# Third attention group: its product with the weights moved from VectorE to GpSimd

## Chip, cores and metric

The kernel runs on one core of a Trainium2 chip. The metric is the device time of one execution in microseconds (us), as the median of several runs. The engines are named as the profile names them: PE is TensorE, DVE is VectorE, ACT is ScalarE, POOL is GpSimd, SP is SyncE.

## What is computed

One encoder layer on two sequences (1024 and 512 tokens, width 1024): three groups of dilated window attention, a Hyena long convolution with FFT-like tables, gates, one output projection and two RMS norms. The piece that the change touches joins the three attention groups. Cut to that, the reference is:

```python
for g, (window, dilation) in enumerate(ATTN_GROUPS):
    o_g, lse_g = _dilated_window_attention(q[:, :, g], k[:, :, g], v[:, :, g], ...)
    outs.append(o_g)
    lses.append(lse_g)
wts = jax.nn.softmax(jnp.stack(lses), axis=0)
attn = jnp.einsum('gbsh,gbshd->bshd', wts, jnp.stack(outs)).reshape(b, s, ATTN_WIDTH)
attn_branch = jnp.einsum('bse,ed->bsd', attn * jax.nn.silu(gate_a), w_br_a)
...
merged = jax.nn.sigmoid(g_a) * attn_branch + jax.nn.sigmoid(g_h) * hy_branch
out = jnp.einsum('bsd,de->bse', merged, w_out)
return x + _rms_norm(out, post_g)
```

## The kernel before

The program is written engine by engine: each engine has one list of instructions in a fixed order, and semaphores tie the lists together. There is no scheduler; what stands first in a list runs first, and an engine that waits holds up all that stands behind it.

The stages follow each other: projections of the Hyena input, the attention (its results go to a buffer `og` in memory, by group and token), the long convolution (12 items), and then the stage that the change touches, which joins the attention groups (from about 1997 to 2117 us of the span), followed by the gates, the branches and the output.

The joining stage has NT = 12 iterations t, one for each 128 tokens:

- POOL loads the three groups' results of iteration t into one of two buffers (`load_og`, L1118, 792 KB). The load for t is issued once iteration t-2 has counted `g_cmb` up, in the loop at L1151.
- DVE takes the minimum over the groups (L2322, L2324), subtracts (L2326, counts `g_sc`), waits for ACT's exponential (L1767, `g_exp`), normalises the weights (L2328 to L2336, counts `g_sc` again), multiplies group 0 into `acc` and group 1 into `tmp` (L2342, 128x512 each), adds them (L2349), multiplies group 2 into `tmp` (L2342 again) and adds it (L2353, counts `g_cmb`).
- PE transposes the sum (L1515, waits for `g_cmb`), between tiles of gate projections (L1193), and DVE multiplies the transposed tile of the iteration before with its gate (`gate`, L2275).
- Between iterations DVE prepares weight blocks and scales: `w_split` (L790 to L811) and `w_max` (L767) after iterations 2 and 5, `span_max` (L2283, L2285) after 4 and 8, `b_power` (L790 to L2292) and `span_lo` (L2296) later. `w_max` and `span_max` each need a maximum over the partitions, which POOL makes with a PARTITION_ALL_REDUCE: `w_allmax` (L774) once before the loop and after the loads of t = 4 and t = 7, `b_allmax` (L1148) after the loads of t = 6 and t = 10 and after the loop. In this stage POOL runs nothing but these reductions and the issues of loads.

Earlier in the program POOL does run TENSOR_TENSOR instructions: `early_sums` (L1012, L1013), `sums` (L1070, L1071), `combine_long` (L1099 to L1104) and `combine_wide` (L1113, L1114). Wherever POOL's list goes from one of the two kinds of instruction to the other, the built program has an instruction of its own ahead of the new kind; the listing of the program calls it ISA, without operands, and the trace MODIFY_POOL_CONFIG.

The core of the iteration on DVE:

```python
weighted(acc, 0)
weighted(tmp, 1)
settle()
chain(dve.tensor_tensor(acc, acc, tmp, ALU.add))
settle()
weighted(tmp, 2)
settle()
dve.tensor_tensor(acc, acc, tmp, ALU.add).then_inc(S["g_cmb"], 1)
```

`settle` waits for DVE's own earlier results.

Of the kernel before, what the change touches and what calls it, by code (L numbers as in the profile page):

```python
# [21 lines left out]
ALU = mybir.AluOpType  # L22
# [4 lines left out]
P = 128  # L27
# [4 lines left out]
NT = T // P  # L32
BANK = 512
HD = 64
# [3 lines left out]
AW = HEADS * HD  # L38
HW = AW // 2
HH = HEADS // 2  # L40
# [201 lines left out]
def build(nc, ins, cst, y_p, y_s):  # L242
# [8 lines left out]
    with ExitStack() as ctx:  # L251
        def sem(name):
            return ctx.enter_context(nc.semaphore(name))

        ARENA = 53200
        mem = ctx.enter_context(nc.sbuf_tensor("mem", [P, ARENA], F32))
# [30 lines left out]
        def halves(a, n, m):  # L287

            return a.bitcast(FP16).rearrange("p (h n m) -> p h n m", h=2, n=n)
# [105 lines left out]
        def hg16(a, n):  # L395
# [4 lines left out]
        ogt = [mem[:, MERGED + i * 6 * OW:MERGED + (i + 1) * 6 * OW].rearrange("p (g a c) -> p g a c", g=3, a=2) for i in range(2)]  # L400
        GSC = MERGED + 12 * OW
        wts = [mem[:, GSC + 64 * i:GSC + 64 * i + 64] for i in range(2)]
        cmb = [mem[:, GSC + 128 + 2 * AW * i:GSC + 128 + 2 * AW * (i + 1)].rearrange("p (a c) -> p a c", a=2) for i in range(2)]

        m16 = halves(mem[:, BASE:BASE + KD * T], KD, T)
        gpost = mem[:, OUT:OUT + D]
# [11 lines left out]
            root_seed g_scale rows_T cols_ok fcols_ok pads_ok n_sq n_mean n_root n_rstd n_scaled n_T n_evA n_evD  # L418
            hn_saved u_ready u_evac u_mid u_tap u_conv h_mm h_arg h_sin b_mm b_rows b_stored b_copied a_ready a_evac
            a_score a_biased a_max a_prob a_pT a_ptcopied a_ov a_oevac f_gen f_gen_used f_ge f_bf f_pq f_r f_im f_y f_post  # L420
            ld_hx ld_ftab ld_itab g_cmb g_sc g_exp m_mul b_maxed b_alled b_scaled b_hi b_lo h_hi h_lo m_acc o_sq o_root o_r o_y""".split()
        S = {n: sem(n) for n in names}
        ld_x = [sem(f"ld_x{i}") for i in range(6)]
        uc_out = [sem(f"uc_out{i}") for i in range(3)]
# [59 lines left out]
        def unit(N):  # L484

            H, n = N // STEPS, N % STEPS
            return H, H // 2, n // 2, n % 2
# [18 lines left out]
        def chans(i):  # L506

            s, q, o = ITEMS[i]
            n = 4 if s else 2
            return n * q, n  # L510
# [168 lines left out]
        def m_wait(eng, n):  # L679
            eng.wait_ge(m_done[n % 8], n // 8 + 1)  # L680
# [89 lines left out]
        def w_allmax(pool, b):  # L770
            pool.wait_ge(S["w_amax"], b + 1)
            if b >= 3:
                pool.wait_ge(S["w_scale"], b - 2)
            pool.partition_all_reduce(amax_all[b % 3], amax[b % 3], P, bass.bass_isa.ReduceOp.max).then_inc(S["w_all"], 1)  # L774
# [216 lines left out]
        def _(pool):  # L991
# [85 lines left out]
            for N in range(NSTEP + 2):  # L1077
# [5 lines left out]
                if N >= 3 and N % 2 == 1:  # L1083
                    H, g, t, _ = unit(N - 2)
# [5 lines left out]
                    a = TOK0[seq] + P * tt // per + r * (P * tt % per)  # L1090
# [26 lines left out]
            def load_og(t):  # L1117
                pool.dma_start(ogt[t % 2], og_d[:, P * t:P * t + P, :, :].rearrange("g p a c -> p g a c")).then_inc(ld_og[t % 2], 16)  # L1118

            for i in range(NI):  # L1120
# [13 lines left out]
                if o == 1:  # L1134
# [6 lines left out]
                    c, nch = chans(i)  # L1141
# [4 lines left out]
            def b_allmax(n):  # L1146
                pool.wait_ge(S["b_maxed"], n + 1)
                pool.partition_all_reduce(b_all_max[n % 3], b_amax[n % 3], P, bass.bass_isa.ReduceOp.max).then_inc(S["b_alled"], 1)  # L1148

            w_allmax(pool, M0 + 2)  # L1150
            for t in range(2, NT):  # L1151
                pool.wait_ge(S["g_cmb"], t - 1)
                load_og(t)
                if t in (4, 7):
                    w_allmax(pool, M0 + 3 + (t - 4) // 3)
                if t in (6, 10):
                    b_allmax((t - 6) // 4)
# [694 lines left out]
        def _(dve):  # L1852
            steps = [0]

            def chain(op):

                op.then_inc(S["dve_steps"], 1)
                steps[0] += 1

            def settle():  # L1860
                dve.wait_ge(S["dve_steps"], steps[0])
# [452 lines left out]
            for t in range(NT):  # L2314
                o, w = ogt[t % 2], wts[t % 2]
                acc, tmp = cmb[t % 2][:, 0, :], cmb[t % 2][:, 1, :]
                nm, den = o[:, :, :, HW:HW + HH], o[:, :, :, HW + HH:OW]
                low, total = (w[:, c:c + 8].rearrange("p (a h) -> p a h", a=2) for c in (0, 56))
                e, ed = (w[:, c:c + 24].rearrange("p (g a h) -> p g a h", g=3, a=2) for c in (8, 32))
                dve.wait_ge(ld_og[t % 2], 16 * (t // 2 + 1))  # L2320

                chain(dve.tensor_tensor(low, nm[:, 0], nm[:, 1], ALU.min))  # L2322
                settle()
                chain(dve.tensor_tensor(low, low, nm[:, 2], ALU.min))  # L2324
                settle()
                dve.tensor_tensor(e, low.unsqueeze(1).to_broadcast([P, 3, 2, HH]), nm, ALU.subtract).then_inc(S["g_sc"], 1)  # L2326
                dve.wait_ge(S["g_exp"], t + 1)
                chain(dve.tensor_tensor(ed, e, den, ALU.mult))  # L2328
                settle()
                chain(dve.tensor_tensor(total, ed[:, 0], ed[:, 1], ALU.add))  # L2330
                settle()
                chain(dve.tensor_tensor(total, total, ed[:, 2], ALU.add))
                settle()
                chain(dve.reciprocal(total, total))
                settle()
                dve.tensor_tensor(e, e, total.unsqueeze(1).to_broadcast([P, 3, 2, HH]), ALU.mult).then_inc(S["g_sc"], 1)  # L2336
                dve.wait_ge(S["g_sc"], 2 * t + 2)
                if t >= 2:
                    m_wait(dve, POS["T", t - 2, 0])

                def weighted(dst, g):
                    chain(dve.tensor_tensor(dst.rearrange("p (a h c) -> p a h c", a=2, h=HH),  # L2342
                                            o[:, g, :, 0:HW].rearrange("p a (h c) -> p a h c", h=HH),
                                            e[:, g].unsqueeze(3).to_broadcast([P, 2, HH, HD]), ALU.mult))

                weighted(acc, 0)
                weighted(tmp, 1)
                settle()
                chain(dve.tensor_tensor(acc, acc, tmp, ALU.add))  # L2349
                settle()  # L2350
                weighted(tmp, 2)
                settle()
                dve.tensor_tensor(acc, acc, tmp, ALU.add).then_inc(S["g_cmb"], 1)  # L2353
                if t >= 1:
                    gate(t - 1)
                if t == 2:
                    w_split(dve, chain, settle, M0 + 2)
                    w_max(dve, M0 + 3)
                if t in (4, 8):
                    span_max(t // 4 - 1)  # L2360
                if t in (5, 9):
                    b_power((t - 5) // 4)
                if t == 5:
                    w_split(dve, chain, settle, M0 + 3)
                    w_max(dve, M0 + 4)
                if t in (6, 10):
                    span_lo((t - 6) // 4)
# [9 lines left out]
            for ns, n in enumerate(GATES):  # L2377
# [16 lines left out]
                if N_A <= ns < N_H:  # L2394
# [4 lines left out]
                    h = hg_tile(x)  # L2399
# [13 lines left out]
                c = slice(BANK * s, BANK * s + BANK)  # L2413
# [39 lines left out]
            for t in range(NT):  # L2453
                a = 4 * (t % 2)
# [52 lines left out]
```

## Time and profile before

| what | value |
|---|---|
| median of 3 runs | 2799.41 us (2797.25 to 2803.05) |
| the profiled execution's own time | 2802.28 us |
| its span, first to last instruction | 2800.5 us |
| PE busy | 2643.6 us, 94% of the span |
| DVE busy | 1514.9 us, 54% |
| ACT busy | 843.1 us, 30% |
| POOL busy | 433.9 us, 15% |
| mean granted TensorE clock | 0.979 |

The page gives busy shares over the whole span, and those are means over stages with different limits. For one stage the trace is asked for that stretch alone: the waits (who waited for whom), the timeline of one engine (start, duration, line, operation, in brackets the idle time ahead of the instruction and what ended it), and one line's instructions (shortest, median and longest duration).

### The profile page before, as it was taken

How to read it: one execution, taken by the hardware profiler on the slowest of the kernel's cores; microseconds unless marked ns; L12 is line 12 of the kernel's file. 1: busy time of each engine (PE TensorE's matmuls, PEld its weight loads, DVE VectorE, ACT ScalarE, POOL GpSimd, SP SyncE). 2: the span in 40 equal slices, each digit the busy share in tenths (PEclk: the TensorE clock that was granted, in tenths of full speed). 3: DMA queues.
4: the chain of work that ended last, by engine and by line, in shares of the span. 5: the costliest groups of instructions: out<-in, count | busy, mean ns of one | idle time of the engine just before them, and what ended most of it. 6: DMA issues, size and time to landing. Idle time of an engine off the chain costs nothing.

```text
span 2800.5 us, 34518 instructions
## 1 busy us (share of the span) xinstructions
PE 2643.6 (94%) x13660; PEld 1527.7 (55%) x13660; DVE 1514.9 (54%) x2152; ACT 843.1 (30%) x1707; POOL 433.9 (15%) x531
## 2 busy tenths in 40 slices
PE   6999899999999999999999998699978999999897
PEld 3444334476767676666565564355533444444486
DVE  5746574132333232224999999488783334533443
ACT  5322223233334344344222231122442112311232
POOL 0113230000000000001433444334100000000000
PEclk9999999999999999999999999899999999999999
DMA  5626662100101011023212421212622120100122
GB/s 209 244 88 262 229 251 80 64 24 28 54 28 54 28 50 49 18 76 124 106 76 105 178 78 68 79 50 70 218 89 90 56 80 16 45 31 31 53 81 86
DMA packets 104265, 255.04 MB, mean 91 GB/s; under 512 B 5419, under 2 KB 75287, under 8 KB 99624
## 3 DMA queue, kind: packets, MB, share of 16 engines
q1 hardware_dynamic: 86472, 144.41, 15.6%
q0 software_dynamic: 17488, 102.11, 9.4%
q10 hardware_dynamic: 144, 6.29, 0.7%
q8 instruction: 110, 1.80, 0.3%
q14 instruction: 51, 0.42, 0.0%
HBM read 170.91 MB, written 88.17 MB: 93 GB/s over the span
## 4 chain that ended last, share of the span: by engine, by line
PE 33%; DVE 10%; issue 4%; ACT 1%; POOL 1%; DMA 1%; SPq 0%; DVEq 0%; ACTq 0%; POOLq 0%
PE ps L1193 22%; PE ps L1390 6%; PE ps L1449 4%; DVE mem L2147 3%; DMA mem<-c_dec 1%; DVE mem L2342 1%; ACT mem L786 1%; DVE mem L767 1%; PE ps L1467 0%; DVE mem L2157 0%; DVE mem L2305 0%; POOL mem L1114 0%; ACT mem L1779 0%; DVE mem L2145 0%; DVE mem L2144 0%
## 5 line engine op out<-in xcount | busy, mean ns | idle before, releaser
L1193 PE MATMUL ps<-mem 128*128 128x512 f16 (+1 forms) x9312 | 1747.4, 348 | 33.2 <-DVE mem L2444 8.0
L1193 PEld LDWEIGHTS ps<-mem 128*128 128x128 f16 x9312 | 928.9, 102 | 817.8 <-issue 76.0
L1390 PE MATMUL ps<-mem 128*128 128x512 f32 (+1 forms) x1104 | 430.2, 545 | 17.8 <-DVE mem L2147 9.9
L1390 PEld LDWEIGHTS ps<-mem 128*128 128x128 f32 x1104 | 209.4, 192 | 230.4 <-issue 209.1
L2024 DVE TENSOR_TENSOR mem<-ps,mem 128x512 f32<-128x512 f32 (+2 forms) x144 | 79.8, 554 | 441.2 <-PE ps L1323 412.3
L786 ACT ACTIVATE mem<-mem 128x2048 f16<-128x2048 f32 (+1 forms) x56 | 108.6, 1940 | 380.9 <-DVE mem L804 372.7
L1673 ACT ACTIVATE mem<-ps 128x512 f32<-128x512 f32 (+1 forms) x144 | 72.5, 503 | 415.8 <-PE ps L1336 415.8
L811 DVE SCALAR_TENSOR_TENSOR mem<-mem 128x2048 f16<-128x2048 f32 (+1 forms) x56 | 127.3, 2273 | 129.9 <-ACT mem L786 129.9
L1449 PE MATMUL ps<-mem 128*128 128x256 f32 x768 | 169.0, 379 | 0.0
L1449 PEld LDWEIGHTS ps<-mem 128*128 128x128 f32 x768 | 145.1, 190 | 20.1 <-issue 1.0
L774 POOL PARTITION_ALL_REDUCE mem<-mem x56 | 29.6, 529 | 740.9 <-DVE mem L767 722.6
L2147 DVE TENSOR_TENSOR mem<-ps,mem 128x1024 f32<-128x1024 f32 x112 | 129.4, 1213 | 8.1 <-PE ps L1390 7.6
L1665 ACT ACTIVATE mem<-mem 128x256 f32<-128x256 f32 (+1 forms) x288 | 129.5, 455 | 13.2 <-DVE mem L2030 12.9
L1091 POOL DMA_DIRECT2D s_og<-mem x72 | 39.4, 547 | 572.9 <-ACT mem L1681 572.9
L767 DVE TENSOR_REDUCE mem<-mem 128x1 f32<-128x2048 f32 (+1 forms) x56 | 123.3, 2203 | 4.7 <-DMA mem<-in_w_in 4.7
L1823 ACT ACTIVATE mem<-ps,mem 128x512 f32<-128x512 f32 x69 | 46.1, 683 | 245.7 <-PE ps L1193 245.7
L1351 PE MATMUL ps<-mem 128*128 128x64 f32 x896 | 117.4, 269 | 0.0
L1351 PEld LDWEIGHTS ps<-mem 128*128 128x128 f32 x896 | 113.1, 194 | 0.0
L1099 POOL TENSOR_TENSOR mem<-mem 128x1024 f32<-128x1024 f32 x32 | 75.6, 2362 | 139.8 <-DVE mem L2147 139.7
L1744 ACT ACTIVATE mem<-ps 128x512 f32<-128x512 f32 x96 | 56.7, 597 | 117.2 <-PE ps L1449 111.6
L1579 ACT ACTIVATE mem<-ps,mem 128x512 f32<-128x512 f32 x72 | 47.6, 682 | 145.2 <-PE ps L1193 145.2
L1654 ACT ACTIVATE mem<-ps,mem 128x512 f32<-128x512 f32 x110 | 74.9, 682 | 49.7 <-PE ps L1193 49.7
(190 smaller groups left out, 2240.6 us busy)
## 6 DMA issues: line engine op xcount, KB each, us to landing
mem<-in_w_in SPq DMA_DIRECT2D x44, 1024.0 KB, 5.2
s_uc<-mem POOLq DMA_DIRECT2D x24, 768.5 KB, 4.0
mem<-s_uc SPq DMA_DIRECT2D x18, 1024.0 KB, 9.5
s_taps<-mem POOLq DMA_DIRECT2D x8, 2048.0 KB, 7.7
s_even<-mem POOLq DMA_DIRECT2D x8, 2048.0 KB, 8.2
mem<-s_taps SPq DMA_DIRECT2D x8, 2048.0 KB
mem<-s_even SPq DMA_DIRECT2D x8, 2048.0 KB, 8.7
s_og<-mem POOLq DMA_DIRECT2D x72, 132.0 KB, 2.0
```

The lines of the kernel that those rows point to most:

```text
L767: dve.tensor_reduce(amax[b % 3], raw_of(b).rearrange("p k c -> p (k c)"), AX.X, ALU.max, apply_absolute_value=True).then_inc(S["w_amax"], 1)
L786: act.activation(w_place(b)[:, 0, 0:chunks(b)], raw_of(b), ACT.Copy, scale=wscale[b % 3]).then_inc(S["w_hi"], 1)
L811: dve.scalar_tensor_tensor(w[:, 1], raw_of(b), wscale[b % 3], w[:, 0], ALU.mult, ALU.subtract).then_inc(S["w_lo"], 1)
L1099: nc.gpsimd.tensor_tensor(yf[:, 2 * p:2 * p + 2, :].rearrange("p b c -> p (b c)"), pr[:, 0:4 * FQ], pr[:, 4 * FQ:8 * FQ], ALU.add).then_in ...
L1193: mm = pe.matmul(out, lhs(a, k), rhs(b, k), start=(k == 0 and x == 0), stop=(k == kc - 1 and x == 2))
L1351: mm = pe.matmul(ps[:, 6 + t % 2, c], pt[N % 2][:, x, P * b:P * b + P], vt[H % 2][:, vi, c], start=(b == 0), stop=(b == len(vs) - 1))
L1390: mm = pe.matmul(out, ftab[:, P * tab:P * tab + P], a[:, comp, :], start=(x == 0), stop=(x == len(terms) - 1))
L1449: mm = pe.matmul(ps[:, fbank(u), FQ * lane + oc:FQ * lane + oc + w], yf[:, 2 * p + b, FQ * im + c:FQ * im + c + P], itab[:, col:col + w], ...
L1654: act.activation(dst, src, ACT.Copy, scale=descale[b]).then_inc(S["a_evac"], 1)
L1665: act.activation(pr[N % 2][:, x, 0:kw], lg[N % 2][:, x, 0:kw], ACT.Exp, bias=o[:, c:c + 1], accum_out=o[:, c + HH:c + HH + 1]).then_inc(S[ ...
L2024: dve.tensor_tensor(l[:, :, c0:c1], ps[:, 2 + N % 2, :].rearrange("p (x c) -> p x c", x=2)[:, :, c0:c1], bias, ALU.add).then_inc(S["a_bias ...
L2147: op = dve.tensor_tensor(o.rearrange("p k a c -> p (k a) c"), z.unsqueeze(1).to_broadcast([P, 4, FQ]), k.rearrange("p k a c -> p (k a) c") ...
```

## The change

POOL gets a new step `weighted_third(t)`: it waits for the second count of `g_sc` of iteration t, multiplies group 2 with its weights into a buffer of its own (`third`, two of them in turn, in words of the arena that nothing else uses in this stage) and counts a new semaphore `g_third`. In POOL's list it stands ahead of each load, and the loop runs two iterations longer without loads. On DVE the second L2342 instruction and one `settle` go, and the last addition waits for `g_third` and reads `third`.

```diff
@@ -401,6 +401,7 @@
         GSC = MERGED + 12 * OW
         wts = [mem[:, GSC + 64 * i:GSC + 64 * i + 64] for i in range(2)]
         cmb = [mem[:, GSC + 128 + 2 * AW * i:GSC + 128 + 2 * AW * (i + 1)].rearrange("p (a c) -> p a c", a=2) for i in range(2)]
+        third = [mem[:, GSC + 128 + 4 * AW + AW * i:GSC + 128 + 4 * AW + AW * (i + 1)] for i in range(2)]
 
         m16 = halves(mem[:, BASE:BASE + KD * T], KD, T)
         gpost = mem[:, OUT:OUT + D]
@@ -418,7 +419,7 @@
             root_seed g_scale rows_T cols_ok fcols_ok pads_ok n_sq n_mean n_root n_rstd n_scaled n_T n_evA n_evD
             hn_saved u_ready u_evac u_mid u_tap u_conv h_mm h_arg h_sin b_mm b_rows b_stored b_copied a_ready a_evac
             a_score a_biased a_max a_prob a_pT a_ptcopied a_ov a_oevac f_gen f_gen_used f_ge f_bf f_pq f_r f_im f_y f_post
-            ld_hx ld_ftab ld_itab g_cmb g_sc g_exp m_mul b_maxed b_alled b_scaled b_hi b_lo h_hi h_lo m_acc o_sq o_root o_r o_y""".split()
+            ld_hx ld_ftab ld_itab g_cmb g_third g_sc g_exp m_mul b_maxed b_alled b_scaled b_hi b_lo h_hi h_lo m_acc o_sq o_root o_r o_y""".split()
         S = {n: sem(n) for n in names}
         ld_x = [sem(f"ld_x{i}") for i in range(6)]
         uc_out = [sem(f"uc_out{i}") for i in range(3)]
@@ -1148,7 +1149,19 @@
                 pool.partition_all_reduce(b_all_max[n % 3], b_amax[n % 3], P, bass.bass_isa.ReduceOp.max).then_inc(S["b_alled"], 1)
 
             w_allmax(pool, M0 + 2)
-            for t in range(2, NT):
+            def weighted_third(t):
+                pool.wait_ge(S["g_sc"], 2 * t + 2)
+                if t >= 2:
+                    pool.wait_ge(S["g_cmb"], t - 1)
+                e = wts[t % 2][:, 8:32].rearrange("p (g a h) -> p g a h", g=3, a=2)
+                nc.gpsimd.tensor_tensor(third[t % 2].rearrange("p (a h c) -> p a h c", a=2, h=HH),
+                                        ogt[t % 2][:, 2, :, 0:HW].rearrange("p a (h c) -> p a h c", h=HH),
+                                        e[:, 2].unsqueeze(3).to_broadcast([P, 2, HH, HD]), ALU.mult).then_inc(S["g_third"], 1)
+
+            for t in range(2, NT + 2):
+                weighted_third(t - 2)
+                if t >= NT:
+                    continue
                 pool.wait_ge(S["g_cmb"], t - 1)
                 load_og(t)
                 if t in (4, 7):
@@ -2348,9 +2361,8 @@
                 settle()
                 chain(dve.tensor_tensor(acc, acc, tmp, ALU.add))
                 settle()
-                weighted(tmp, 2)
-                settle()
-                dve.tensor_tensor(acc, acc, tmp, ALU.add).then_inc(S["g_cmb"], 1)
+                dve.wait_ge(S["g_third"], t + 1)
+                dve.tensor_tensor(acc, acc, third[t % 2], ALU.add).then_inc(S["g_cmb"], 1)
                 if t >= 1:
                     gate(t - 1)
                 if t == 2:
```

POOL's list from the loads of t = 2 to 4 to the load of t = 7, in the program before (L1118 is `load_og`, L774 `w_allmax`, L1148 `b_allmax`; the two reductions are called ISA here, with an operand):

```order
L1118 DMA mem<-s_og 128x3x528 [waits g_cmb] x3
L774 ISA mem<-mem 128x1 [waits w_scale,w_amax]
L1118 DMA mem<-s_og 128x3x528 [waits g_cmb] x2
L1148 ISA mem<-mem 128x1 [waits b_maxed]
L1118 DMA mem<-s_og 128x3x528 [waits g_cmb]
```

In the changed program, from the multiplication of t = 2 to the load of t = 5 (lines count one higher, and L1157 is the new multiplication):

```order
L1157 TENSOR_TENSOR mem<-mem 128x512 [waits g_cmb,g_sc]
L1119 DMA mem<-s_og 128x3x528 [waits g_cmb]
L775 ISA
L775 ISA mem<-mem 128x1 [waits w_scale,w_amax]
L1157 ISA
L1157 TENSOR_TENSOR mem<-mem 128x512 [waits g_cmb,g_sc]
L1119 DMA mem<-s_og 128x3x528 [waits g_cmb]
```

Between two loads POOL's list now holds the multiplication of the iteration before last and, around the reduction, two rows that are ISA alone. Those rows, without operands, are new: in this stage the program before has none of them, the changed one has ten (five ahead of a multiplication, for t = 0, 3, 5, 6 and 9, and five ahead of a reduction, the last one behind t = 11).

DVE in iteration t = 4, from the normalised weights (L2336) to the last addition, before:

```order
L2336 TENSOR_TENSOR mem<-mem 128x24
L2342 TENSOR_TENSOR mem<-mem 128x512 x2
L2349 TENSOR_TENSOR mem<-mem 128x512
L2342 TENSOR_TENSOR mem<-mem 128x512
L2353 TENSOR_TENSOR mem<-mem 128x512
```

and in the changed program, with the waits:

```order
L2349 TENSOR_TENSOR mem<-mem 128x24 [waits dve_steps]
L2355 TENSOR_TENSOR mem<-mem 128x512 [waits g_sc]
L2355 TENSOR_TENSOR mem<-mem 128x512
L2362 TENSOR_TENSOR mem<-mem 128x512 [waits dve_steps]
L2365 TENSOR_TENSOR mem<-mem 128x512 [waits g_third,dve_steps]
```

One multiplication has gone from DVE's list, and the last addition (L2353 before, L2365 now) has a second wait, for POOL.

## Rows read from the trace of the kernel before

**Rows 1.** Waits from 1990 to 2105 us: total us, times, longest.

```profile
POOL mem L1118 <- DVE mem L2353: 56.5, 10, 7.6
PE ps L1515 <- DVE mem L2353: 17.2, 6, 5.9
```

**Rows 2.** Timeline of PE at the end of the stage: start, duration us.

```profile
2110.84 4.45 PE L1193 MATMUL ps<-mem 128*128 128x512 f16 x12 [4.19 <-DVE mem L2296]
```

**Rows 3.** Timeline of DVE: L2353 of iterations 2 to 9, and what triggers a reduction.

```profile
2016.40 0.69 DVE L2353 TENSOR_TENSOR mem<-mem 128x512 f32<-128x512 f32 x1
...
2028.54 0.69 DVE L2353 TENSOR_TENSOR mem<-mem 128x512 f32<-128x512 f32 x1
...
2033.73 0.69 DVE L2342 TENSOR_TENSOR mem<-mem 128x512 f32<-128x512 f32 x1
2034.46 0.69 DVE L2353 TENSOR_TENSOR mem<-mem 128x512 f32<-128x512 f32 x1
...
2038.20 0.16 DVE L2285 TENSOR_REDUCE mem<-mem 128x1 f32<-128x4 f32 x1
...
2043.03 0.69 DVE L2353 TENSOR_TENSOR mem<-mem 128x512 f32<-128x512 f32 x1
...
2047.82 2.28 DVE L767 TENSOR_REDUCE mem<-mem 128x1 f32<-128x2048 f32 x1
...
2054.76 0.69 DVE L2353 TENSOR_TENSOR mem<-mem 128x512 f32<-128x512 f32 x1
...
2068.87 0.69 DVE L2353 TENSOR_TENSOR mem<-mem 128x512 f32<-128x512 f32 x1
...
2077.44 0.69 DVE L2353 TENSOR_TENSOR mem<-mem 128x512 f32<-128x512 f32 x1
```

**Rows 4.** Timeline of DVE from iteration 0 into 1, and iteration 4's L2328.

```profile
2002.12 0.69 DVE L2353 TENSOR_TENSOR mem<-mem 128x512 f32<-128x512 f32 x1
...
2003.12 0.18 DVE L2326 TENSOR_TENSOR mem<-mem 128x24 f32<-128x24 f32 x1
2006.62 0.18 DVE L2328 TENSOR_TENSOR mem<-mem 128x24 f32<-128x24 f32 x1 [3.31 <-ACT mem L1767]
...
2030.61 0.18 DVE L2328 TENSOR_TENSOR mem<-mem 128x24 f32<-128x24 f32 x1 [0.29 <-ACT mem L1767]
```

**Rows 5.** Timeline of POOL in the stage: a reduction and an issue of a load.

```profile
1997.56 0.35 POOL L774 PARTITION_ALL_REDUCE mem<-mem  x1 [3.50 <-DVE mem L767]
...
2035.45 0.76 POOL L1118 DMA_DIRECT2D mem<-s_og  x1 [5.16 <-DVE mem L2353]
```

**Rows 6.** POOL's line L1012 from 183 to 198 us: durations ns, first and last start.

```profile
L1012 POOLq MODIFY_POOL_CONFIG  x2: 38/40/42, 184.7 to 184.8; - x2
```

**Rows 7.** Timeline of POOL in earlier stages: first instructions of the other kind.

```profile
197.32 0.72 POOL L1012 TENSOR_TENSOR mem<-mem 128x256 f32<-128x256 f32 x1 [12.60 <-DVE mem L1981]
...
224.96 0.72 POOL L1012 TENSOR_TENSOR mem<-mem 128x256 f32<-128x256 f32 x1 [6.98 <-issue]
...
258.46 0.72 POOL L1012 TENSOR_TENSOR mem<-mem 128x256 f32<-128x256 f32 x1 [7.43 <-issue]
...
285.31 0.76 POOL L774 PARTITION_ALL_REDUCE mem<-mem  x1 [5.95 <-issue]
...
350.01 0.71 POOL L1012 TENSOR_TENSOR mem<-mem 128x256 f32<-128x256 f32 x1 [9.50 <-issue]
...
1972.50 0.72 POOL L774 PARTITION_ALL_REDUCE mem<-mem  x2 [6.35 <-issue]
```

**Rows 8.** Timelines of POOL and DVE where both read two operands from SBUF.

```profile
1504.91 1.28 POOL L1104 TENSOR_TENSOR mem<-mem 128x512 f32<-128x512 f32 x1
...
1509.75 2.12 POOL L1103 TENSOR_TENSOR mem<-mem 128x512 f32<-128x512 f32 x1 [1.23 <-DVE mem L2157]
...
1510.66 2.29 DVE L2097 TENSOR_TENSOR mem<-mem 128x1024 f32<-128x1024 f32 x1
...
1517.40 1.22 DVE L2102 TENSOR_TENSOR mem<-mem 128x1024 f32<-128x1024 f32 x1
```

## Prediction, before the changed kernel was run

> **What bounds the kernel now.** On the page PE is busy 94% of the span, but that is a mean over all stages, so the stage of the change is read by itself. First the waits there [rows 1]: six times PE waits for the last addition L2353, 17.2 us together, and the stage ends with PE idle for 4.19 us until DVE's L2296 [rows 2]. So here DVE's list sets the pace, and PE has idle time to give. DVE itself waits for ACT's exponential: 0.29 us in an ordinary iteration, 3.31 at iteration 1 [rows 4], where ACT was held up by a tile of PE; at iteration 10 ACT is late too, but because it had waited for DVE. Then DVE's timeline [rows 3]: what counts is the stretch from the end of one L2353 to the start of the next, because the change lets POOL decide when L2353 may start. Last POOL: in this stage it waits almost always (56.5 us for L2353 alone, [rows 1]), which makes it look free. What it takes to make POOL multiply is read from earlier stages [rows 6 to 8].
>
> **What goes.** One 128x512 multiplication per iteration. From its start to that of L2353 it takes 2034.46 - 2033.73 = 0.73 us [rows 3]. Twelve are removed. Iteration 0's would be swallowed by the 3.31 us wait that follows [rows 4], so at most 11 x 0.73 = 8.0 us can be won.
>
> **What comes: twelve multiplications on POOL.** A POOL TENSOR_TENSOR of 128x512 f32 takes 1.28 us alone [rows 8]. Its weights operand repeats each value 64 times, which no row shows: not below 1.28, since the elements are as many, and above bounded by the longest of rows 8, 2.12, which would add 12 x 0.84 = 10.1 us at most; I take the row of the same shape, 1.28. By itself that would fit under DVE's two multiplications and one addition, three times some 0.7 us.
>
> **First term: the engines share a way into SBUF.** In rows 8 POOL's instruction takes 2.12 instead of 1.28 us while DVE runs instructions with two SBUF operands, and DVE's 128x1024 takes 2.29 instead of 1.22. The starts show turns: POOL's begins at 1509.75 and ends at 1511.87, DVE's begins at 1510.66 and ends only 1.08 after that. All three DVE instructions that should cover POOL's have two SBUF operands, so POOL's comes between them and costs DVE 2.29 - 1.22 = 1.07 us. Less the 0.73 saved that is +0.34 for each iteration without a code load ahead (t = 1, 2, 4, 7, 8, 10, 11): 7 x 0.34 = 2.4 us. Bounds: -0.73 without contention, +0.55 if DVE loses the whole 1.28. The page SBUF — State Buffer of the Trainium skill, section "SBUF: two separate sides", calls the shared port pair an exclusive lock held for the whole instruction, also against a DVE instruction with two SBUF inputs; by that full 1.28 the term would be 3.9 us, and the rows bear it out but for 0.2 us per instruction.
>
> **Second term: POOL's code.** The order shows ten new ISA rows, each where POOL's list goes from reductions to multiplications or back. Earlier in this trace the same instruction precedes every such change, and the first instruction of the other kind then starts late, waiting for nothing else: after 6.98, 7.43 and 9.50 us for a TENSOR_TENSOR behind one of POOL's own DMAs, after 5.95 and 6.35 for a reduction behind TENSOR_TENSORs [rows 7]. The load begins at the configuring instruction and not at the first use: at 184.7 it was issued [rows 6], and at 197.32 the TENSOR_TENSOR came the moment DVE released it [rows 7]. So a load can hide, if POOL has time between its neighbours. In the loop it has not. Four times (2 to 3, 4 to 5, 5 to 6, 8 to 9) POOL must, from the end of L2353(t): issue the load of og (0.30 later, 0.76 long, [rows 5]), load the reduction's code, reduce (0.35, [rows 5]), load the multiplication's code, multiply (1.28), and tell DVE (0.10, an estimate below the 0.30 that the issue took). For the first load, behind a DMA of 792 KB, I take the middle row, 7.43; for the second, behind a reduction with no DMA of POOL just issued, 6.35, the nearest row in time. Sum: 0.30 + 0.76 + 7.43 + 0.35 + 6.35 + 1.28 + 0.10 = 16.57 us. The trigger (L767 or L2285) comes earlier than the first load ends, 3.2 or 6.4 us after L2353 [rows 3], so it adds nothing. DVE's own stretches, end of L2353 to start of the next [rows 3], are 11.45, 7.88, 11.04 and 7.88, together 38.25. DVE is thus held for 4 x 16.57 - 38.25 = 28.0 us. The 0.73 and the contention are within these stretches and not counted again.
>
> The page GPSIMD Engine Reference of the Trainium skill, section "2.1 Instruction dispatch", puts the load of freshly loaded code at about 6 us, measured as 5.95. Row 285.31 agrees to the digit; those behind POOL's own DMAs are longer, and I let the rows decide. With 5.95 throughout the whole sum would be 23.0 us (4 x 14.69 - 38.25 = 20.5, 0.1 at the start, 2.4), not 32.
>
> **Third term: the start.** The reduction of rows 5 ends at 1997.91, and the first code load starts there. POOL's loads of og have just been issued, so 7.43 again: multiplication from 2005.34, L2353(0) at 2006.72 instead of 2002.12. L2326 follows 1.00 later, L2328 another 0.18 + 0.29 after it: 2008.19 against 2006.62 [rows 4]. The 3.31 us wait swallows most; +1.6 remains (0.1 with 5.95, 3.6 with 9.50).
>
> **Costed at nothing.** The fifth load for a reduction, behind t = 11: b_power(2) wants its answer only after DVE's w_split and w_max with their wait for ACT; without that cover up to 6.35 us. The loads of og come later with L2353, as does what reads them. PE's transposes move with DVE, and PE had 17.2 us idle. ACT's exponentials wait for DVE as before. The buffers lie in words written only after `g_cmb` has reached 12.
>
> **The sum.** 28.0 + 1.6 + 2.4 = 32.0 us. DVE's list sets the end of the stage and PE the stages behind it, so all of it should arrive at the end: 2802.28 + 32.0 = 2834.3 for the profiled execution, which lies 2.9 above the median; against the median **2831.4**. With every load at 5.95, no contention and the start at 0.1 the sum is 20.5 + 0.1 - 5.1 = 15.5 (2814.9); with every load at 9.50, full blocking and 3.6 it is 48.9 + 3.6 + 3.9 = 56.4 (2855.8). Nine loads all at one end are unlikely, so I draw both in.
>
> **Rivals.**
>
> *The change does what it says* (faster). POOL is idle 56.5 us in ten waits, its code is loaded in them as it was at 184.7, and the two engines don't meet: 11 x 0.73 = 8.0 us less, 2791.4. It decides if a pair of loads fits into DVE's 7.88 to 11.45 us stretches, which after the 2.79 us of the other steps leaves some 2.5 us for a load in the short ones, and no row has one under 5.95. Against the second half stand rows 8. Chance 0.03.
>
> *Only the contention.* The loads hide, the turns on SBUF stay: 11 x 0.34 = 3.7 us, 2803.1. For it: the gaps on POOL; against it: the same rows 7. Chance 0.04.
>
> *The code is loaded at the first use, not ahead.* Then the reduction's load starts with its trigger, 3.2 us after L2353 twice and 6.4 twice (L2285 and L767 of rows 3; the other two lie alike) instead of 1.06: with the 0.10 to POOL 2 x 2.24 + 2 x 5.44 = 15.4 more, 47.4 in all, 2846.8. The second load starts as before, since the weights are ready by then. In a sentence of its own: the same section of GPSIMD Engine Reference says that the first call pays. Row 197.32 speaks against it. Chance 0.05.
>
> **How the numbers follow.** The forecast has 0.88. The range 2818 to 2848 takes in +18.6 to +48.6, the bounds drawn in, and the first-use case; it leaves out the two cheap cases and the extremes. A measurement of this kernel can tell about 0.2%, 5.6 us, from no change. The first rival is faster (0.03), the second lies within 0.2% (0.04), the forecast and the third are slower (0.93).
>
> **What would show it.** Right: on POOL ten pairs of configuring instructions from 1997 us on, idle times of 6 to 9.5 us named "issue" ahead of the multiplications of t = 3, 5, 6 and 9; on DVE waits of 6 to 9.5 us ahead of L2365 at the same t, released by POOL's L1157; at the other t POOL's multiplication or a DVE neighbour lengthened by about 1 us; PE's waits for L2365 grown by some 30 us; stages from the gates on unchanged in length. Wrong: a short wait ahead of L2365 at t = 5 and 9, where the stretch is tightest, or a loss that doesn't arrive at the end because PE's later work takes it up.

## The result, and the profile after

The changed kernel takes **2834.68 us** (median of 4 runs, 2831.89 to 2836.53) against 2798.33 us for the kernel before (median of 4 runs): a ratio of **1.0123, 95% interval 1.0111 to 1.0135**, which makes 34.4 us; the two medians as they stand differ by 36.4 us. The profiled execution of the changed kernel took 2836.53 us with a span of 2834.7 us, 34.2 us more than the profiled span before.

Where the time went is read first from the busy times by stretch: the joining stage, and all that follows the first matmuls for which PE waits for ACT's L1823 (L1836 in the changed kernel). PE starts them at 2119.18 us before and at 2152.73 us after. The columns are the stretch, its length, the busy time and count of each engine, the mean granted clock, the DMA engines' busy share and GB/s. Before:

```profile
1990.00:2119.20 129.20, 103.70 (x464) 47.94 (x463) 102.25 (x221) 59.89 (x62) 14.88 (x25) 0.93 0.36 116
2119.20:2800.50 681.30, 652.89 (x3564) 350.27 (x3564) 272.93 (x428) 142.39 (x235) 18.10 (x39) 0.98 0.17 56
```

After:

```profile
1990.00:2152.70 162.70, 105.14 (x464) 48.73 (x462) 100.06 (x209) 59.84 (x62) 32.35 (x37) 0.84 0.29 91
2152.70:2834.70 682.00, 653.61 (x3564) 350.59 (x3564) 272.89 (x428) 142.43 (x235) 18.03 (x39) 0.98 0.17 56
```

The stage is longer by 33.5 us and the 680 us behind it by 0.7. DVE has less to do in the stage (102.25 to 100.06 us), and POOL twice as much (14.88 to 32.35). Yet the stage is a quarter longer: but for POOL's 17.5 us the added time is idle time of every engine, so the waits have to tell it. The mean granted clock of TensorE is lower in the longer stage, 0.84 against 0.93, but PE's busy time there is only 1.4 us longer, and behind the stage the clock is 0.98 in both: the clock carries next to nothing of the loss.

Waits of the changed kernel from 1990 to 2140 us (columns as in [rows 1]):

```profile
PE ps L1528 <- DVE mem L2365: 49.2, 8, 12.5
...
DVE mem L2365 <- POOL mem L1157: 38.8, 5, 10.6
POOL mem L1157 <- issue: 36.0, 5, 7.8
...
POOL mem L1149 <- issue: 15.0, 2, 7.6
POOL mem L775 <- issue: 14.5, 2, 7.5
```

This is a chain of three. POOL waits for nothing that the profile shows ("issue") five times before its product L1157 and four times before a reduction (L1149, L775). DVE waits for that product five times, 38.8 us, where it had no wait for POOL in this stage before. PE waits for DVE 49.2 us where it had waited 17.2 [rows 1], 32.0 more.

POOL's timeline shows where:

```profile
2005.88 1.03 POOL L1157 TENSOR_TENSOR mem<-mem 128x512 f32<-128x512 f32 x1 [7.76 <-issue]
...
2016.02 1.53 POOL L1157 TENSOR_TENSOR mem<-mem 128x512 f32<-128x512 f32 x1 [1.75 <-DVE mem L2349]
2019.85 0.80 POOL L1119 DMA_DIRECT2D mem<-s_og  x1 [2.30 <-DVE mem L2365]
2027.64 0.38 POOL L775 PARTITION_ALL_REDUCE mem<-mem  x1 [6.98 <-issue]
2034.80 1.03 POOL L1157 TENSOR_TENSOR mem<-mem 128x512 f32<-128x512 f32 x1 [6.79 <-issue]
...
2051.21 0.38 POOL L1149 PARTITION_ALL_REDUCE mem<-mem  x1 [7.42 <-issue]
2058.74 1.03 POOL L1157 TENSOR_TENSOR mem<-mem 128x512 f32<-128x512 f32 x1 [7.15 <-issue]
...
2069.28 0.45 POOL L775 PARTITION_ALL_REDUCE mem<-mem  x1 [7.47 <-issue]
2076.60 1.03 POOL L1157 TENSOR_TENSOR mem<-mem 128x512 f32<-128x512 f32 x1 [6.87 <-issue]
...
2101.45 0.38 POOL L1149 PARTITION_ALL_REDUCE mem<-mem  x1 [7.57 <-issue]
2109.31 1.03 POOL L1157 TENSOR_TENSOR mem<-mem 128x512 f32<-128x512 f32 x1 [7.48 <-issue]
```

Nine times POOL stands still for 6.8 to 7.8 us before the first instruction of another kind. Between 2016.02 and 2034.80 one can follow a whole stretch: product of t = 2, issue of a load, 6.98 us of nothing, a reduction of 0.38 us, 6.79 us of nothing, the product of t = 3. Where the product before it was a product too (2016.02), there is no such gap.

DVE's timeline shows what that does to the last addition, L2365 (the L2353 of [rows 3, 4]):

```profile
2007.02 0.69 DVE L2365 TENSOR_TENSOR mem<-mem 128x512 f32<-128x512 f32 x1 [5.44 <-POOL mem L1157]
...
2009.57 2.14 DVE L2355 TENSOR_TENSOR mem<-mem 128x512 f32<-128x512 f32 x2
...
2012.47 0.69 DVE L2365 TENSOR_TENSOR mem<-mem 128x512 f32<-128x512 f32 x1
...
2018.86 0.69 DVE L2365 TENSOR_TENSOR mem<-mem 128x512 f32<-128x512 f32 x1
...
2025.13 1.21 DVE L768 TENSOR_REDUCE mem<-mem 128x1 f32<-128x1024 f32 x1
...
2028.20 1.29 DVE L2355 TENSOR_TENSOR mem<-mem 128x512 f32<-128x512 f32 x2
...
2035.94 0.69 DVE L2365 TENSOR_TENSOR mem<-mem 128x512 f32<-128x512 f32 x1 [5.72 <-POOL mem L1157]
...
2041.98 0.69 DVE L2365 TENSOR_TENSOR mem<-mem 128x512 f32<-128x512 f32 x1
...
2059.88 0.69 DVE L2365 TENSOR_TENSOR mem<-mem 128x512 f32<-128x512 f32 x1 [10.12 <-POOL mem L1157]
...
2077.74 0.69 DVE L2365 TENSOR_TENSOR mem<-mem 128x512 f32<-128x512 f32 x1 [6.92 <-POOL mem L1157]
...
2092.09 0.69 DVE L2365 TENSOR_TENSOR mem<-mem 128x512 f32<-128x512 f32 x1
...
2110.45 0.69 DVE L2365 TENSOR_TENSOR mem<-mem 128x512 f32<-128x512 f32 x1 [10.58 <-POOL mem L1157]
```

Five waits, at t = 0, 3, 5, 6 and 9, and no other. The row at 2009.57 is the other price: the pair of products takes 2.14 us where POOL multiplies at the same time, and 1.29 where it doesn't (2028.20).

### The profile page after: what moved, and what is told of

Its sections match the earlier page's. It is cut to its first block and busy times, and to the rows that moved or that the text cites. A ratio compares the mean times of both kernels' runs of the same rounds, so it can differ in the third digit from the quotient of the medians.

```text
span 2834.7 us, 34560 instructions
## 1 busy us (share of the span) xinstructions
PE 2646.3 (93%) x13660; PEld 1529.2 (54%) x13660; DVE 1512.4 (53%) x2140; ACT 843.1 (30%) x1707; POOL 451.1 (16%) x543
## 5 line engine op out<-in xcount | busy, mean ns | idle before, releaser
L1403 PE MATMUL ps<-mem 128*128 128x512 f32 (+1 forms) x1104 | 430.5, 546 | 17.5 <-DVE mem L2160 9.9
L775 POOL PARTITION_ALL_REDUCE mem<-mem x56 | 29.9, 535 | 743.1 <-DVE mem L768 704.7
L1678 ACT ACTIVATE mem<-mem 128x256 f32<-128x256 f32 (+1 forms) x288 | 129.5, 455 | 13.1 <-DVE mem L2043 12.5
L768 DVE TENSOR_REDUCE mem<-mem 128x1 f32<-128x2048 f32 (+1 forms) x56 | 123.2, 2202 | 3.8 <-DMA mem<-in_w_in 3.7
L1836 ACT ACTIVATE mem<-ps,mem 128x512 f32<-128x512 f32 x69 | 46.1, 683 | 247.0 <-PE ps L1206 247.0
```

What stands on the lines that cost most here:

```text
L768: dve.tensor_reduce(amax[b % 3], raw_of(b).rearrange("p k c -> p (k c)"), AX.X, ALU.max, apply_absolute_value=True).then_inc(S["w_amax"], 1)
L1403: mm = pe.matmul(out, ftab[:, P * tab:P * tab + P], a[:, comp, :], start=(x == 0), stop=(x == len(terms) - 1))
L1678: act.activation(pr[N % 2][:, x, 0:kw], lg[N % 2][:, x, 0:kw], ACT.Exp, bias=o[:, c:c + 1], accum_out=o[:, c + HH:c + HH + 1]).then_inc(S[ ...
```

## The experiments

The theory: the loss is POOL's code loads, which come in pairs in four of the iterations, and can't be hidden there because DVE waits for the product behind the second one. The rivals: the shared way into SBUF, or the hand-over to POOL and back, costs the time (POOL's work alone would then be as slow), and the loads begin only at first use. Where a length of ten iterations is given below, it is from the start of the last addition of t = 1 to that of t = 11 on DVE's timeline; it is 84.35 us before (2010.47 to 2094.82) and 115.60 after (2012.47 to 2128.07). Comparing this length avoids the scatter of whole executions, which for the kernel before lay between 2795.13 and 2805.58 us. Run beside these experiments, the kernel before had a median of 2800.75 us (19 runs; the first four experiments) and 2800.5 us (21 runs; the next two).

### The loads without the work

POOL's product is cut to one value per partition, DVE multiplies all three groups as before, and still waits for POOL:

```diff
-                nc.gpsimd.tensor_tensor(third[t % 2].rearrange(...), ...)
+                nc.gpsimd.tensor_tensor(third[t % 2][:, 0:1], ogt[t % 2][:, 2, 0, 0:1], wts[t % 2][:, 24:25], ALU.mult
+                                        ).then_inc(S["g_third"], 1)
...
+                weighted(tmp, 2)
+                settle()
                 dve.wait_ge(S["g_third"], t + 1)
-                dve.tensor_tensor(acc, acc, third[t % 2], ALU.add).then_inc(S["g_cmb"], 1)
+                dve.tensor_tensor(acc, acc, tmp, ALU.add).then_inc(S["g_cmb"], 1)
```

> DVE does the third multiplication itself again, as before the change, but still waits for POOL ahead of the last addition; POOL's instruction is a product of one element per partition (128x1) at the same places, so that all ten configuring instructions stay. Theory (the loads of POOL's code cost the time): POOL's path between two L2353 loses only about 0.9 us of multiplication, so the four stretches are still some 16.2 us against 38.25 in all before, 26.6 us, and 0.8 at the start: about 27 us slower than before, 2825. Rival (contention for SBUF): a product of one element holds the port for no time, so no change, 2798. Rival (the hand-over itself costs, twelve times alike): the whole 34 us, spread over all twelve iterations.

Measured: 2828.23 us, ratio 1.0095 [1.008, 1.011], 27.5 us over the median before. The ten iterations take 112.31 us, 27.96 more than before. Its waits from 1985 to 2140 us:

```profile
POOL mem L1157 <- issue: 34.9, 5, 7.4
DVE mem L2366 <- POOL mem L1157: 30.6, 5, 8.4
...
POOL mem L775 <- issue: 15.3, 2, 7.8
POOL mem L1149 <- issue: 14.8, 2, 7.6
```

POOL's idle times before the products are 34.9 us against 36.0, although the work behind them has all but gone. So most of the loss, some 27 of 34 us, comes without the work. POOL's timeline shows a second thing:

```profile
2030.35 0.18 POOL L1157 TENSOR_TENSOR mem<-mem 128x1 f32<-128x1 f32 x1 [6.75 <-issue]
...
2033.83 0.68 POOL L1157 TENSOR_TENSOR mem<-mem 128x1 f32<-128x1 f32 x1 [1.27 <-DVE mem L2348]
```

An instruction of 0.18 us takes 0.68 us when it meets DVE's pair of products, 0.50 us more. Asked for singly, the first product of that pair runs from 2033.78 to 2034.47; POOL's instruction ends at 2034.51, so most of its 0.68 us is waiting. DVE's pair takes 1.29 us there, as without a neighbour.

### The work without the loads, and its control

The reductions before and inside the loop become an addition of 128x1 on POOL, so that POOL never needs the other code there (the maxima over the partitions are left out of the computation). Once on the changed kernel, once on the kernel before, as a control:

```diff
-            w_allmax(pool, M0 + 2)
+            w_stand(M0 + 2)
...
-                    w_allmax(pool, M0 + 3 + (t - 4) // 3)
+                    w_stand(M0 + 3 + (t - 4) // 3)
...
-                    b_allmax((t - 6) // 4)
+                    b_stand((t - 6) // 4)
```

> The changed kernel with the five reductions over partitions at and in the joining loop left out (the scales of two weight blocks fewer, of one ahead of the loop and of two spans of attention are then made per partition, from twice the partition's own maximum, by a 128x1 addition on POOL); the 128x512 products on POOL stay, and no code has to be loaded in the loop. Theory (loads): the four long waits and the one at the start go; what stays is the turns on SBUF, 0.11 to 0.12 us in each of eleven iterations: 1.3 us slower than before, 2800, not to be told from none. Rival (contention): still some 34 us, 2833.

> The kernel before with the same five reductions left out in the same way; DVE does all three products. It is what the run of the products without loads is to be compared with. Every theory expects the time of before within 2 us: nobody waited for these reductions.

Measured: 2801.99 us, ratio 1.0007 [0.9998, 1.0016], with the work on POOL, and 2801.06 us, 0.9998 [0.9989, 1.0007], for the control. The ten iterations take 85.55 and 84.33 us: 1.22 us more for the moved work, 0.12 per iteration; the two ratios differ by 0.0009, some 2.5 us with the start in it. So the work itself gains nothing and costs next to nothing; the rival that puts the loss on SBUF or on the hand-over falls.

One part of the expectation was wrong, that the start would be free of loads. Waits of the first of the two kernels, 1985 to 2140 us, and a row of DVE's timeline:

```profile
POOL mem L1154 <- issue: 11.2, 1, 11.2
...
DVE mem L2374 <- POOL mem L1166: 5.2, 1, 5.2
...
1990.41 2.28 DVE L768 TENSOR_REDUCE mem<-mem 128x1 f32<-128x2048 f32 x1
```

POOL comes into the stage with the code of the reductions, which it ran last (at 1972.50 in [rows 7]), so one load remains ahead of the first addition. It stands behind three of POOL's own DMAs; its configuring instruction runs at 1989.3, and the addition L1154 starts 11.2 us later, at 2000.44. That addition also waits for DVE's L768, which ends at 1992.69, 7.75 us before it starts. So this place doesn't tell whether the load took 11 us or began only some 3 us later; the control has the same pair of numbers (11.1 and 7.7 us). DVE waits 5.2 us for POOL at t = 0; most of that is taken from the wait for ACT at t = 1, which goes down from 3.3 to 0.29 us as in the changed kernel.

### Two of the four pairs of loads taken out

Only the two reductions of the spans (`b_allmax`, at t = 4 and 8) are replaced, on the changed kernel; the one before the loop and the two of the weights stay:

```diff
-                    b_allmax((t - 6) // 4)
+                    b_stand((t - 6) // 4)
```

> The changed kernel with only the two reductions of the attention spans in the loop left out (per partition instead, by a 128x1 addition): the pairs of loads from t = 4 to 5 and from 8 to 9 go, those from 2 to 3 and 5 to 6 and the one at the start stay. Theory (loads, place by place): the stretch from 4 to 5 had grown by 9.33 us and that from 8 to 9 by 9.79, and both fall to +0.1: about 15 us slower than before, 2813. Rival (contention or hand-over): the change keeps all its products, so 34 us, 2833.

Measured: 2813.83 us, ratio 1.0043 [1.0026, 1.006], 13.1 us over the median before, 12.0 by the ratio (some 15 were expected). Five starts of the last addition on DVE's timeline:

```profile
2040.20 0.69 DVE L2374 TENSOR_TENSOR mem<-mem 128x512 f32<-128x512 f32 x1
...
2048.88 0.69 DVE L2374 TENSOR_TENSOR mem<-mem 128x512 f32<-128x512 f32 x1
...
2067.41 0.69 DVE L2374 TENSOR_TENSOR mem<-mem 128x512 f32<-128x512 f32 x1 [7.58 <-POOL mem L1166]
...
2081.78 0.69 DVE L2374 TENSOR_TENSOR mem<-mem 128x512 f32<-128x512 f32 x1
...
2090.46 0.69 DVE L2374 TENSOR_TENSOR mem<-mem 128x512 f32<-128x512 f32 x1
```

From t = 4 to 5 it is now 8.68 us, and from 8 to 9 again 8.68: in the changed kernel they were 17.90 and 18.36, before the change 8.57 twice [rows 3]. From 5 to 6, where the reduction stayed, it is 18.53 (17.86 in the changed kernel). The loss sits exactly where a reduction stands between two products, and goes with it, place by place.

### The loads kept, and covered

Here the product runs on POOL only in the seven iterations that have no load ahead of them; in the other five DVE multiplies as before. A product of one column behind a reduction makes POOL load the code at once, long before it is wanted:

```diff
+            def early_code():
+                nc.gpsimd.tensor_tensor(wsc[:, 99:100], ident[:, 0:1], ident[:, 0:1], ALU.mult)
...
-                weighted_third(t - 2)
+                if t - 2 in ON_POOL:
+                    weighted_third(t - 2)
...
+                    early_code()
```

`ON_POOL` is (1, 2, 4, 7, 8, 10, 11).

> POOL multiplies only in the seven iterations that have no load ahead of them (t = 1, 2, 4, 7, 8, 10, 11); in the five others DVE does. A product of one element, waiting for nothing, stands behind the reductions, so that the multiplication's code is loaded at once; there are four pairs of loads or fewer, none awaited at once. Theory (a load costs only where somebody waits for it): 7 x 0.11 of turns on SBUF, and a few us where a load of og now stands behind a load of code (t = 5 and 11): 1 to 5 us slower than before, 2799 to 2803. Rival (each product on POOL costs): seven twelfths of 34 us, 20 us, 2818.

Measured: 2801.55 us, ratio 1.0006 [0.9997, 1.0015]. Waits of this kernel from 1985 to 2140 us:

```profile
POOL mem L1153 <- issue: 28.4, 4, 7.4
...
POOL mem L1150 <- issue: 14.6, 2, 7.3
...
POOL mem L775 <- issue: 7.1, 1, 7.1
...
DVE mem L2375 <- POOL mem L1162: 3.0, 2, 1.5
```

POOL still stands still for 50.1 us in seven loads (28.4 + 14.6 + 7.1), of the same 7 us each, but DVE waits for POOL only 3.0 us, some 1.5 us each at t = 4 and 10, where POOL comes to its product late behind a load and the issue of a DMA. So loads that nobody waits for cost nothing that can be measured here. And seven products on POOL, loads hidden, gain nothing either: what DVE saves it loses to the meeting in SBUF at five of them (its pair takes 2.14 us there) and to those waits at the other two. The ten iterations take 86.28 us, 1.93 more than before.

### The product on ACT

What remains of the idea is to take the third product from DVE without the two prices. ACT multiplies it here, by eight activations of 128x64, each with its weight as the scale per partition; POOL does what it did before. So that ACT comes to the exponentials in time, the evacuations of two gate tiles are put together in every other iteration:

```diff
+                act.wait_ge(S["g_sc"], 2 * t + 2)
+                if t >= 2:
+                    act.wait_ge(S["g_cmb"], t - 1)
+                for y in range(8):
+                    act.activation(third[t % 2][:, HD * y:HD * y + HD], ogt[t % 2][:, 2, y // HH, HD * (y % HH):HD * (y % HH) + HD],
+                                   ACT.Copy, scale=wts[t % 2][:, 24 + y:25 + y]).then_inc(S["g_third"], 1)
...
-                weighted(tmp, 2)
-                settle()
-                dve.tensor_tensor(acc, acc, tmp, ALU.add).then_inc(S["g_cmb"], 1)
+                dve.wait_ge(S["g_third"], 8 * t + 8)
+                dve.tensor_tensor(acc, acc, third[t % 2], ALU.add).then_inc(S["g_cmb"], 1)
```

> The third product goes to ACT instead, as eight copies of 128x64 with a scale per partition, behind the exponential; the evacuations of PE's gate tiles on ACT are done two at a time in every other iteration, so that ACT changes its table less often. ACT needs no code load and does not share DVE's way into SBUF. Theory: DVE wins the 0.73 us in eleven iterations if ACT is done within about 2 us: 8 us faster than before, 2790. Rival (ACT becomes late: its exponential then waits behind the eight copies, and a copy of 128x64 costs over 0.25 us): no gain or some us slower.

Measured: **2794.77 us, ratio 0.9979 [0.997, 0.9988]**, faster than the kernel before by about 5.9 us, and than the changed one by about 40. DVE's timeline in it, with one row of ACT's:

```profile
2013.17 0.69 DVE L2292 TENSOR_TENSOR mem<-ps,mem 128x512 f32<-128x512 f32 x1 [1.44 <-ACT mem L1796]
...
2029.34 0.69 DVE L2369 TENSOR_TENSOR mem<-mem 128x512 f32<-128x512 f32 x1
...
2032.49 1.29 DVE L2359 TENSOR_TENSOR mem<-mem 128x512 f32<-128x512 f32 x2
2032.49 2.03 ACT L1773 ACTIVATE mem<-mem 128x64 f32<-128x64 f32 x8 [1.11 <-DVE mem L2353]
...
2033.82 0.69 DVE L2366 TENSOR_TENSOR mem<-mem 128x512 f32<-128x512 f32 x1
2034.62 0.69 DVE L2369 TENSOR_TENSOR mem<-mem 128x512 f32<-128x512 f32 x1
```

The pair takes 1.29 us, as without any neighbour: ACT's copies run beside it and don't lengthen it. The last addition starts 0.80 us after the one before it, so ACT's product is there in time, and an ordinary iteration (t = 3 to 4) takes 5.28 us where it took 5.92 [rows 3]. The ten iterations take 78.76 us, 5.59 less. What is missing to the 8.0 us that the prediction worked out as the most to be won is partly such waits as the first row's: DVE's gate waits 1.44 us for an evacuation that ACT now makes later. The kernel has two edits, the product on ACT and the evacuations in pairs, and the second was not run alone. Seven of the ten intervals are 0.63 to 0.65 us shorter, which is the product that DVE no longer makes. One, from t = 9 to 10, is 2.06 us shorter, since DVE waits there 1.70 us for ACT's exponential in place of 3.12; that part may come from the pairs of evacuations.

### The same product with two full operands

POOL's product took 1.03 us, and not the 1.28 of a product of the same size in the convolution [rows 8]. This kernel gives it group 1 in place of the repeated weights:

```diff
-                                        e[:, 2].unsqueeze(3).to_broadcast([P, 2, HH, HD]), ALU.mult).then_inc(S["g_third"], 1)
+                                        ogt[t % 2][:, 1, :, 0:HW].rearrange("p a (h c) -> p a h c", h=HH), ALU.mult).then_inc(S["g_third"], 1)
```

> The changed kernel with one edit: POOL multiplies group 2 with group 1, both 128x512 operands without repeated values, in place of the weights (this leaves the weighting of group 2 out of the computation). The work per instruction and the code loads stay. If the repeated operand is what made POOL's multiplication 1.03 us in place of the 1.28 of the convolution stage, it takes 1.28 alone here, some 1.8 when it meets DVE, and DVE's pair of multiplications grows from 2.14 to about 2.36 us where they meet. If the operands make no difference (the stage or the buffer does), it stays at 1.03 alone and 1.53 to 1.55 met. The whole time should differ from the changed kernel's by under 4 us either way (12 x 0.25 = 3.0 us at most, 9 code loads untouched).

One run: 2834.73 us, beside 2799.89 for the kernel before. POOL's line L1157 in the changed kernel (shortest, median and longest duration in ns):

```profile
L1157 POOL TENSOR_TENSOR mem<-mem x12: 1032/1534/1547, 2005.9 to 2125.2; 128x512 f32<-128x512 f32 x12
```

and with two full operands:

```profile
L1157 POOL TENSOR_TENSOR mem<-mem x12: 1251/1757/1772, 2001.2 to 2123.5; 128x512 f32<-128x512 f32 x12
```

DVE's pair beside it, on the timeline:

```profile
2011.37 2.37 DVE L2355 TENSOR_TENSOR mem<-mem 128x512 f32<-128x512 f32 x2
```

So it is the operand that repeats its values which makes POOL's product shorter by 0.22 us, and what DVE loses goes with it: 2.37 - 1.29 = 1.08 us against 2.14 - 1.29 = 0.85.

## Why the prediction was right, point by point

The forecast was 2831.4 us within 2818 to 2848; 2834.68 came out, and the mechanism was the one it named. Its sum was 32.0 us, and the trace shows 34.2 between the two spans. By its own steps:

| step | forecast, us | measured, us |
|---|---|---|
| first term, contention, iterations without a load ahead | +2.4 | +1.1 |
| second term, four stretches with two loads each | +28.0 | +30.2 |
| third term, the start | +1.6 | +1.8 |
| costed at nothing (all else) | 0 | +1.2 |

The first two terms erred in opposite directions, so the sum came nearer than its parts: in that much it was luck.

**Second term.** From the end of one L2365 to the start of the next, the four stretches are 16.39, 17.21, 17.17 and 17.67 us, 68.44 together, where 66.28 was forecast and 38.25 stood before. The loads for the reductions, forecast at 7.43, were 6.98, 7.42, 7.47 and 7.57. The step that was mis-sized is "for the second, behind a reduction with no DMA of POOL just issued, 6.35, the nearest row in time": the loads for the multiplication were 6.79, 7.15, 6.87 and 7.48, together 28.29 and not 25.40. The row it took is of a load the other way (a reduction behind products); the trace of before has no load for a product right behind a reduction. The shorter product gave 4 x 0.25 = 1.0 of these 2.9 us back; issues and reductions that took some hundredths longer make up the rest.

**First term.** "Costs DVE 2.29 - 1.22 = 1.07 us" held for two full operands (1.08 in the last experiment), but POOL's product repeats its weights, takes 1.03 us and costs DVE 0.85. Less the saved 0.73 that is +0.12 in an ordinary iteration, and not +0.34. The six intervals between t = 1 and 11 that have no load grew by 1.06 us: five by 0.11 to 0.13, and that from t = 1 to 2 by 0.46, of which 0.25 is a wait of DVE for the data of `og`, whose load is issued later. The seventh such product, t = 1, lies within the start. The forecast had bounded POOL's product from below by 1.28, "since the elements are as many"; that reason was wrong.

A product that meets DVE is longer on POOL too, 1.53 us. Asked for singly, in iteration 1 DVE's first product runs from 2009.57 to 2010.26, POOL's from 2009.63 to 2011.16, and DVE's second from 2010.18 to 2011.71. Taken with the lengths without a neighbour (1.03 on POOL, 0.68 on DVE), POOL waits some 0.50 us for DVE's first product and DVE's second 0.85 us for POOL's. The page SBUF — State Buffer of the Trainium skill, section "SBUF: two separate sides", has the port pair locked for the whole instruction. The runs agree but for some 0.2 us: 1.25 us on POOL cost DVE 1.08, and 1.03 cost it 0.85.

**Third term.** The first load took 7.76 us, forecast 7.43; L2365 of t = 0 came 4.90 us later, forecast 4.60, and of this the wait for ACT at t = 1 swallowed the forecast part, going from 3.31 [rows 4] to 0.29. From the first L2326 (now L2339) to the last addition of t = 1 it is 14.46 us, 12.68 before: +1.78.

**Costed at nothing.** The fifth load for a reduction, behind t = 11, is hidden: POOL's reduction there waits 6.64 us for DVE (L2298), not for "issue". The rest, 1.2 us, is the stage's later begin (0.2), the way from the last addition to PE (0.3) and 0.7 in the 680 us behind, none of it beyond what single executions differ by.

**The rivals.** The change does not do what it says: the loads are waited for, and where none is, the contention takes more than the 0.73 saved. "Only the contention" falls with the five long waits; what it would look like is near what the kernel without the loads shows, 1.0007 of the time before. **Loaded at first use** falls by one place of the changed kernel's timelines above: POOL's issue ends at 2020.65, DVE's L768, which triggers the reduction, at 2026.34, and the reduction runs at 2027.64. Had the load begun with the trigger, 6.98 us would have ended at 2033.32. (The start of the kernel without the loads, above, would fit either rule; this place fits only one.) The configuring instructions stand there too; line L775 from 1990 to 2140 us:

```profile
L775 POOLq MODIFY_POOL_CONFIG  x4: 37/37/37, 2020.9 to 2062.1; - x4
```

The first of them comes at 2020.9, right behind the issue. The page GPSIMD Engine Reference of the Trainium skill, section "2.1 Instruction dispatch", says that the first call pays for freshly loaded code, about 6 us. Here the load begins at the configuring instruction, a call that comes late enough pays nothing, and the loads of this stage were 6.8 to 7.8 us.

**What would show it.** The signs came, all but the size of DVE's waits: ten pairs of configuring instructions (L1157 has ten of them, L775 four, L1149 six), idle times ahead of the products of t = 3, 5, 6 and 9, DVE's waits at the same t, PE's waits up by 32.0, later stages unchanged. The waits at t = 5 and 9 were the long ones (10.12 and 10.58 us, against 5.72 and 6.92 at t = 3 and 6), since DVE has least to do there. Only one of the four lies within the forecast 6 to 9.5 us: what DVE waits is a pair of loads less its own work in that stretch, and not the length of a load.

## What to carry to other kernels

Idle time of POOL is no spare time where its list would go back and forth between two kinds of instruction (here TENSOR_TENSOR and PARTITION_ALL_REDUCE): count the changes of kind, and for each ask whether somebody waits for the first instruction behind it. A change cost some 7 us in this stage only where somebody did. A tiny instruction of the coming kind, placed early, started the load under cover here; how much would be hidden without it was not run. And where DVE's instructions beside it read two operands from SBUF, a product moved from DVE to POOL costs what it saves and more (0.85 us lost against 0.73 saved here), while ACT took the same product, with a scale per partition, without lengthening DVE's own (1.29 us).

## What the runs showed of the hardware that was not expected

- A POOL multiplication of 128x512 with one operand that repeats each value 64 times took 1.03 us, with two full operands 1.25: not the number of elements alone sets its time.
- A POOL instruction of one element per partition, 0.18 us by itself, took 0.68 us when it met a product on DVE. It ended 0.04 us after DVE's first product; DVE's pair was not lengthened (1.29 us).
- POOL's code load took 6.8 to 7.8 us in both directions in this stage, also behind a reduction with no DMA of POOL just issued. Behind three of POOL's own DMAs 11.2 us passed from the configuring instruction to the first use, in which the load may have begun late. Why it varies was not tried.
